# Turning the operands of a chunked RWKV scan with VectorE and GpSimd instead of TensorE

**Profile.** How to read it: one execution, slowest core, us unless ns; L and a number is a source line. 1 busy time by engine, 2 the same in 40 slices (tenths; PEclk the granted TensorE clock), 3 DMA queues, 4 the chain that set the end, 5 groups by cost and what they waited for, 6 DMA issues and landing times.

```text
span 2116.3 us, 35416 instructions
## 1 busy us (share of the span) xinstructions
PE 2065.4 (98%) x15034; PEld 1614.2 (76%) x15034; DVE 1109.4 (52%) x1804; ACT 810.2 (38%) x1371; POOL 330.5 (16%) x391
## 2 busy tenths in 40 slices
PE   8989999999999999998999999999999999999999
PEld 6857888888766699995778774558887777888887
DVE  4265444444657644445535765554554546666432
ACT  4364423232555422224323546654334443223221
POOL 0551000000304400002200016641231020000000
PEclk9999999999999999999999999999999999999999
DMA  5212232232342110000347210012332223332222
GB/s 183 76 39 89 93 99 91 94 95 90 100 152 80 60 43 4 4 4 24 103 123 261 80 51 1 1 66 94 100 105 95 70 90 92 98 99 91 92 92 85
DMA packets 46749, 174.94 MB, mean 83 GB/s; under 512 B 5071, under 2 KB 5583, under 8 KB 45824
## 3 DMA queue, kind: packets, MB, share of 16 engines
q1 hardware_dynamic: 43488, 154.12, 22.5%
q0 software_dynamic: 3104, 18.56, 2.7%
HBM read 166.30 MB, written 10.55 MB: 84 GB/s over the span
## 4 chain that ended last, share of the span: by engine, by line
PE 93%; DVE 3%; ACT 2%; issue 1%; DMA 0%; POOL 0%; SPq 0%; DVEq 0%; ACTq 0%
PE ps L301 22%; PE ps L302 22%; PE ps L306 22%; PE ps L2634 8%; PE ps L1426 2%; PE ps L1013 2%; PE ps L2647 2%; PE ps L1410 1%; PE ps L1690 1%; ACT arena L1521 1%; PE ps L1379 1%; DVE arena L1482 1%; DVE arena L1466 1%; PE ps L2055 1%; PE ps L1847 1%
## 5 line engine op out<-in xcount | busy, mean ns | idle before, releaser
L281 ACT ACTIVATE w_hi<-wring 128x1024 fp32r<-128x1024 f32 (+1 forms) x267 | 279.7, 1048 | 591.9 <-PE ps L306 568.1
L287 DVE TENSOR_TENSOR w_lo<-wring,w_hi 128x1024 fp32r<-128x1024 f32 (+1 forms) x267 | 329.6, 1235 | 231.4 <-ACT w_hi L281 230.0
L301 PE MATMUL ps<-ffn_input_hi,w_hi 128*128 128x512 f32 x352 | 139.5, 396 | 0.0
L302 PE MATMUL ps<-ffn_input_hi,w_lo 128*128 128x512 f32 x352 | 139.1, 395 | 0.0
L2634 PE MATMUL ps<-arena 64*64 64x64 f32 x3776 | 127.7, 219 | 3.6 <-issue 2.2
L2634 PEld LDWEIGHTS ps<-arena 64*64 64x64 f32 x3776 | 122.8, 135 | 10.7 <-issue 8.3
L2734 ACT ACTIVATE arena<-ps 128x512 f32<-128x512 f32 x94 | 56.1, 597 | 162.7 <-PE ps L2634 162.7
L1568 POOL TENSOR_TENSOR arena<-arena 128x512 f32<-128x512 f32 (+3 forms) x160 | 111.4, 721 | 31.8 <-DVE arena L1474 26.8
L301 PE MATMUL ps<-gate_input_hi,w_hi 128*128 128x512 f32 x256 | 106.1, 415 | 1.5 <-ACT gate_input_hi L830 1.5
L301 PE MATMUL ps<-mlp_input_hi,w_hi 128*128 128x512 f32 x256 | 101.6, 397 | 0.0
L301 PE MATMUL ps<-mlp_hi,w_hi 128*128 128x512 f32 x256 | 101.2, 395 | 0.0
(11 more groups left out here) (445 smaller groups left out, 4419.0 us busy)
## 6 DMA issues: line engine op xcount, KB each, us to landing
wring<-weights SPq DMA_DIRECT2D x276, 512.0 KB, 3.5
bias_wide_scratch<-bias_line_scratch POOLq DMA_DIRECT2D x1, 4096.0 KB, 24.5
arena<-bias_wide_scratch POOLq DMA_DIRECT2D x1, 4096.0 KB, 18.2
wring<-weights SPq DMA_DIRECT2D x8, 384.0 KB, 3.0
arena<-x_t SPq DMA_DIRECT2D x4, 512.0 KB, 7.4
xn_scratch<-arena POOLq DMA_DIRECT2D x1, 2048.0 KB, 7.4
x_scratch<-arena POOLq DMA_DIRECT2D x1, 2048.0 KB, 9.8
arena<-xn_scratch POOLq DMA_DIRECT2D x1, 2048.0 KB, 8.7
```

The lines of the kernel that those rows point to most:

```text
L281: act.activation(self.w_hi[:, m % SPLIT, 0:n], self.wring[:, g % RING, 0:n], ACT.Copy).then_inc(self.w_hi_ready, 1)
L287: dve.tensor_tensor(self.w_lo[:, m % SPLIT, 0:n], self.wring[:, g % RING, 0:n], self.w_hi[:, m % SPLIT, 0:n].bitcast(F32), ALU.subtract).t ...
L301: pe.matmul(out, hi[:, c, :], src.hi[:, at + c, :], start=(at + c == 0), stop=False)
L302: pe.matmul(out, lo[:, c, :], src.hi[:, at + c, :], start=False, stop=False)
```

**Timings so far.**

- median of three runs: 2117.74 us
- profiled execution, span: 2116.3 us
- TensorE matmul busy: 2065.4 us, 98%
- VectorE busy: 1109.4 us, 52%
- ScalarE busy: 810.2 us, 38%
- GpSimd busy: 330.5 us, 16%
- the chain that ended last: TensorE 93%, VectorE 3%, ScalarE 2%
- the scan's products (L2634): from 735.2 to 968.4 us

**Computes.**

```python
def rwkv7_scan(r, w, k, v, a, b):
    def step(state, inp):
        r_t, w_t, k_t, v_t, a_t, b_t = inp
        sa = jnp.einsum('bhvk,bhk->bhv', state, a_t)
        state = state * w_t[:, :, None, :] + sa[..., None] * b_t[:, :, None, :] + v_t[..., None] * k_t[:, :, None, :]
        return state, jnp.einsum('bhvk,bhk->bhv', state, r_t)
    s0 = jnp.zeros((B, H, N, N), jnp.float32)
    _, ys = lax.scan(step, s0, xs)
    return jnp.swapaxes(ys, 0, 1)
```

**Modification.** The 30 products with the identity and ScalarE's 30 copies of them are gone. For k, b and v of a chunk, VectorE transposes the tile [128, 8, 64] in blocks of 32x32, once into the output tile, where the diagonal blocks of each 64x64 matrix are then right, and once into a tile `turned`; GpSimd copies the two off-diagonal blocks of each head from there to each other's place, in four copies of 32 partitions by 8x32 elements. `turned` is one tile for all, so that each turn waits for the four copies of the turn before. For the inverse, one VectorE transpose suffices, since only its diagonal 32x32 blocks are filled. vn gets a second buffer. The turned tile and that buffer lie in `root_in` and `root_y`. The diff:

```diff
--- before.py
+++ after.py
@@ -2588,10 +2588,10 @@
 
 
 
-    PERIOD = (("next", "x"), ("now", "vn"), ("now", "k_ra0"), ("now", "k_ra1"), ("now", "mn"), ("now", "g"),
+    PERIOD = (("next", "x"), ("now", "k_ra0"), ("now", "k_ra1"), ("now", "g"),
               ("next", "b_ra0"), ("next", "b_ra1"), ("now", "m4"), ("now", "rhs"), ("next", "d2"), ("next", "d2t"),
-              ("now", "half"), ("now", "kn"), ("next", "d4"), ("next", "d2_dm0"), ("next", "d2_dm1"), ("now", "cross"),
-              ("next", "d8"), ("next", "m2"), ("now", "sa"), ("now", "bn"), ("next", "m3"), ("now", "bonus"), ("now", "y"),
+              ("now", "half"), ("next", "d4"), ("next", "d2_dm0"), ("next", "d2_dm1"), ("now", "cross"),
+              ("next", "d8"), ("next", "m2"), ("now", "sa"), ("next", "m3"), ("now", "bonus"), ("now", "y"),
               ("now", "z"))
     FIRST = ("x", "b_ra0", "d2", "d2t", "d4", "d2_dm0", "d2_dm1", "b_ra1", "d8", "m2", "m3")
 
@@ -2603,8 +2603,16 @@
         for c in range(-1, NCH):
             for which, step in self.PERIOD if c >= 0 else [("next", step) for step in self.FIRST]:
                 at = c if which == "now" else c + 1
-                if 0 <= at < NCH - (step in ("kn", "bn", "z")):
+                if 0 <= at < NCH - (step == "z"):
                     self.t[at][step] = k.take_aux()
+        self.turn_at = {}
+        for c in range(-1, NCH):
+            for name, at, wanted in (("k", c, 0 <= c < NCH - 1), ("b", c, 0 <= c < NCH - 1), ("v", c + 1, c + 1 < NCH)):
+                if wanted:
+                    self.turn_at[name, at] = len(self.turn_at)
+        self.turned = k.sem("scan_turned_blocks_ready")
+        self.swapped = k.sem("scan_swapped_blocks_ready")
+        self.inverse_turned = k.sem("scan_inverse_turned")
         self.state_ready = k.sem("scan_state_ready")
         self.one_plus_d = k.sem("scan_one_plus_d_ready")
         self.rkk_ready = k.sem("scan_rkk_ready")
@@ -2612,11 +2620,41 @@
     def chunk(self, ap, c):
         return ap[:, :, c * CH:(c + 1) * CH]
 
+    def in_tokens(self, name, c):
+
+        b = self.buf
+        return {"k": b["kn"], "b": b["bn"], "v": b["vn"][c % 2]}[name]
+
+    def wait_tokens(self, eng, name, c):
+        eng.wait_ge(self.swapped, 4 * (self.turn_at[name, c] + 1))
+
+    def turn(self, dve, name, c):
+
+        b, i = self.buf, self.turn_at[name, c]
+        src = self.chunk({"k": self.prep.rkv[1], "b": self.prep.bb, "v": self.prep.rkv[2]}[name], c)
+        if i:
+            dve.wait_ge(self.swapped, 4 * i)
+        dve.transpose(b["turned"], src)
+        dve.transpose(self.in_tokens(name, c), src).then_inc(self.turned, 1)
+
+    def swap(self, pool, name, c):
+
+        b, dst = self.buf, self.in_tokens(name, c)
+        pool.wait_ge(self.turned, self.turn_at[name, c] + 1)
+        for e in range(2):
+            for i, j in ((0, 1), (1, 0)):
+                src = b["turned"][(2 * e + i) * 32:(2 * e + i + 1) * 32, :, j * 32:(j + 1) * 32]
+                pool.tensor_copy(dst[(2 * e + j) * 32:(2 * e + j + 1) * 32, :, i * 32:(i + 1) * 32], src).then_inc(
+                    self.swapped, 1)
+
+    def gpsimd(self, pool):
+        for name, c in self.turn_at:
+            self.swap(pool, name, c)
+
     def tensor(self, pe):
         k, b = self.k, self.buf
-        r, kx, v = self.prep.rkv
+        r, kx, _ = self.prep.rkv
         aa, bb = self.prep.aa, self.prep.bb
-        ident = k.const("ident64")
 
         def cut(ap, p, e):
             return ap[e * HD:(e + 1) * HD, p, :]
@@ -2630,8 +2668,7 @@
                     ready(pe, p)
                 for e in range(2):
                     for i, (lhs, rhs) in enumerate(terms):
-                        right = ident[e * HD:(e + 1) * HD, :] if rhs is None else cut(rhs, p, e)
-                        mm = pe.matmul(cut(out, p, e), cut(lhs, p, e), right, start=(i == 0),
+                        mm = pe.matmul(cut(out, p, e), cut(lhs, p, e), cut(rhs, p, e), start=(i == 0),
                                        stop=(i == len(terms) - 1))
             mm.then_inc(k.aux_full, 1)
 
@@ -2657,8 +2694,8 @@
             now, nxt, more = c >= 0, n < NCH, 0 <= c < NCH - 1
             if now:
                 t = self.t[c]
-                ac, bc, kc, rc, vc = (self.chunk(x, c) for x in (aa, bb, kx, r, v))
-                x32, x64, rbt = b["x32"][c % 2], b["x64"][c % 2], b["rbt"][c % 2]
+                ac, kc, rc = (self.chunk(x, c) for x in (aa, kx, r))
+                x32, x64, rbt, vn = b["x32"][c % 2], b["x64"][c % 2], b["rbt"][c % 2], b["vn"][c % 2]
                 ra = lambda p, c=c: self.ra[:, :, p * S + c * CH:p * S + (c + 1) * CH]
             if nxt:
                 tn = self.t[n]
@@ -2666,22 +2703,22 @@
                 ra_n = lambda p, n=n: self.ra[:, :, p * S + n * CH:p * S + (n + 1) * CH]
                 product(tn["x"], (an_, bn_), ready=None if now else self.prep.wait_keys)
             if now:
-                product(t["vn"], (vc, None))
                 twin(t, "k_ra", kc, ra)
                 drained(t, "m3")
-                product(t["mn"], (b["ml1"], None))
                 product(t["g"], (x32, b["ml1"]))
             if nxt and now:
                 twin(tn, "b_ra", bn_, ra_n)
             elif nxt:
                 product(tn["b_ra0"], (bn_, an_))
             if now:
-                drained(t, "mn", "g")
+                pe.wait_ge(self.inverse_turned, c + 1)
+                drained(t, "g")
                 product(t["m4"], (b["mn"], b["g"]))
-                drained(t, "k_ra0", "k_ra1", "vn")
+                drained(t, "k_ra0", "k_ra1")
+                self.wait_tokens(pe, "v", c)
                 if c:
                     pe.wait_ge(self.state_ready, c)
-                product(t["rhs"], (b["akt"], b["vn"]), *([(ac, b["z"])] if c else []))
+                product(t["rhs"], (b["akt"], vn), *([(ac, b["z"])] if c else []))
             if nxt:
                 drained(tn, "x", "b_ra0", *(["b_ra1"] if now else []))
                 product(tn["d2"], (b["dt"], b["d"]))
@@ -2689,8 +2726,6 @@
             if now:
                 drained(t, "m4", "rhs")
                 product(t["half"], (b["ml0"], b["rhs"]))
-            if more:
-                product(t["kn"], (kc, None))
             if nxt:
                 drained(tn, "d2", "d2t")
                 product(tn["d4"], (b["d2t"], b["d2"]))
@@ -2708,8 +2743,6 @@
             if now:
                 drained(t, "cross")
                 product(t["sa"], (b["ml0"], b["cross"]))
-            if more:
-                product(t["bn"], (bc, None))
             if nxt:
                 drained(tn, "d8", "m2")
                 product(tn["m3"], (b["d8"], b["me0"]))
@@ -2719,10 +2752,10 @@
                 pe.matmul(k.aux(t["bonus"]), k.const("head_sum"), row(b["rkk"]), start=True, stop=True).then_inc(
                     k.aux_full, 1)
                 drained(t, "sa", *([] if c else ["b_ra1"]))
-                product(t["y"], *([(b["z"], rc)] if c else []), (b["sa"], rbt), (b["vn"], b["rkt"]))
+                product(t["y"], *([(b["z"], rc)] if c else []), (b["sa"], rbt), (vn, b["rkt"]))
             if more:
-                drained(t, "bn", "kn")
-                product(t["z"], (b["bn"], b["sa"]), (b["kn"], b["vn"]))
+                self.wait_tokens(pe, "b", c)
+                product(t["z"], (b["bn"], b["sa"]), (b["kn"], vn))
 
     def scalar(self, act):
 
@@ -2738,8 +2771,6 @@
             now, nxt, more = c >= 0, c + 1 < NCH, 0 <= c < NCH - 1
             if now:
                 t = self.t[c]
-                copy(t["vn"], b["vn"])
-                copy(t["mn"], b["mn"])
                 copy(t["g"], b["g"])
                 copy(t["rhs"], b["rhs"])
             if nxt:
@@ -2748,16 +2779,12 @@
                 copy(tn["d2t"], b["d2t"])
             if now:
                 copy(t["half"], b["half"])
-            if more:
-                copy(t["kn"], b["kn"])
             if nxt:
                 copy(tn["d4"], b["d4"])
             if now:
                 copy(t["cross"], b["cross"])
             if nxt:
                 copy(tn["d8"], b["d8"])
-            if more:
-                copy(t["bn"], b["bn"])
             if now:
                 copy(t["y"], self.chunk(self.prep.rkv[0], c))
 
@@ -2791,6 +2818,10 @@
                 x = src(tn["x"])
                 dve.tensor_tensor(b["d"], x, mask("diag16"), ALU.mult)
                 done(dve.tensor_tensor(b["x32"][n % 2], x, mask("off16"), ALU.mult), tn["x"])
+            if more:
+                if c == 0:
+                    self.prep.wait_scaled(dve)
+                self.turn(dve, "k", c)
             if now:
                 t = self.t[c]
                 for half in range(2):
@@ -2818,6 +2849,10 @@
             if now:
                 summed(t["m4"], "ml0", "ml1", t["m3"])
                 self.weigh(dve, c)
+            if more:
+                if c == 0:
+                    self.prep.wait_keys(dve, 7)
+                self.turn(dve, "b", c)
```

(8 more changed lines are left out.)

**Effect.** New time over old: 0.9874, so faster.

The changed kernel takes 2092.42 us, the median of four runs (2088.6 to 2094.15), beside 2119.52 us (2115.32 to 2121.91) for the kernel before: a ratio of 0.9874, 95% interval 0.9859 to 0.989, or 27.1 us less. The profiled executions differ by 24.8 us, 2116.3 and 2091.5 us. Over the 13 runs of the kernel before that accompany the experiments its median is 2117.43 us (2113.18 to 2122.71), and beside that the changed kernel takes 25.0 us less; the gain is known to a few microseconds, and the trace gives it more closely.

The account below looks back on a forecast made before the run. TensorE was taken to bound the kernel in the scan; 28.2 us of removed products less 5 us of returning waits gave 23 us saved, 2094.5 us, range 2089 to 2105.

Parts of the forecast that it names:

- Each product is worth its pitch, 0.94 us: TensorE in the scan: products of 16 small matmuls run back to back, so removing 30 x 0.94 us saves 28.2 us.
- ScalarE's copies were nobody's wait: ScalarE in the scan: it loses 30 copies that nobody was short of.
- Seven transposes at the 0.69 us of an addition fit: VectorE, each chunk: seven added transposes cost 4.8 us, making 18 us busy of some 25.
- the slack that the order of work was said to leave: VectorE: the longest burst before a product needing it grows by 1.4 us; the order of work leaves about that much.
- GpSimd's copies at up to 1.6 us each, 20 us a chunk, just fit: GpSimd, each chunk: twelve quarter copies of 256 elements, priced from a 719 ns row for 112 elements, still fit.
- Slower because of GpSimd: GpSimd's cross-partition copies take over 2.4 us each and set the chunk's length; time near 2130 us; chance of slower 0.04.
- Waits give back 0.5 us a chunk and 1 us in the prologue, 5 us in all: Scan: short waits that removed products covered return, some 0.2 to 0.9 us each; 4 us over chunks plus the prologue.
- The d4 product was expected to wait for the copy of d2t: TensorE in a chunk: d4 now follows where a removed product stood and needs that copy, costing some 0.2 to 0.9 us.
- the wait of m3: TensorE in a chunk: m3 moves up to about 857.3, before the me0 sum ends at 858.24; some 0.2 to 0.9 us.
- About 1 us is lost in the prologue: Prologue, before the scan's chunks: v's turn stands ahead of the last sum, costing about 1 us.

**Why the prediction was right, and where it was off.**

The forecast was 2094.5 us (2089 to 2105); 2092.4 us were measured. It was right about what bounds the scan and what a product is worth; the waits that come back were priced at more than twice what they are, and the cost of GpSimd's copies at four times. The main cause of the gain: TensorE is busy without a break through the scan's steady chunks, and 30 of its products, 0.933 us each, 28.0 us in all, were taken off it. With these products put back and read by nothing, ScalarE's full copies still gone and the transposes still made elsewhere, the kernel took 2119.8 us, 1.0003 of the time before (0.9991 to 1.0015).

- *Each product is worth its pitch, 0.94 us, since products run back to back.* Right. A chunk shrank from 28.40 to 24.89 us, and the last one, where two products went and no wait came, by 1.87 us.
- *ScalarE's copies were nobody's wait.* Right: banks freed by copies of 8 columns instead of 512 changed nothing, 28.40 us a chunk either way. This was seen with the products in place.
- *Seven transposes at the 0.69 us of an addition fit.* Right for the steady chunks: they took 0.67 to 0.71 us, and VectorE was busy 16.84 us in 25. In chunk 0 the slack that the order of work was said to leave fell short by 0.4 us, at d2. The Trainium skill, "Vector Engine (DVE) Microarchitecture Reference", section 3.8, says that the transpose is pipelined to one element per cycle and lane; the trace agrees, transposes of 512 elements a lane taking 669 to 711 ns and elementwise rows of that size 684 to 692. The room is small, though: with every transpose made twice a chunk took 25.75 us, and the kernel 2102.8 us.
- *GpSimd's copies at up to 1.6 us each, 20 us a chunk, just fit.* The conclusion held, the size was far off. The figure of 719 ns was read as that of a copy of 112 elements in another stage. It is the mean of four shapes: 379 ns for 112 elements, 590 for 240, 828 for 368 and 1079 for 496, all of 128 partitions, so that the nearest shape gives about 0.6 us for 256 (an estimate). The new copies, of 32 partitions, took 394 ns, 1.75 us for four, 4.72 us in a 25 us window. Slower because of GpSimd was therefore never near: with three times as many copies a steady chunk stayed at 24.9 us, and the scan lost 2.1 us, in chunk 0.
- *Waits give back 0.5 us a chunk and 1 us in the prologue, 5 us in all.* This is the term that was mis-sized. The scan gave back 28.0 - 26.0 = 2.0 us: 0.22 us in each of the six chunks between the first and the last, 1.3 us, and 0.7 us in chunk 0. Two steps failed. The d4 product was expected to wait for the copy of d2t; that copy's recorded end lies 0.04 us behind the place where d4 could start (877.87 and 877.83 in the trace before), and d4's own copy follows half's after 0.95 us instead of 0.93 (863.46 and 862.51 us), so at most 0.02 us were lost. And the wait of m3 was priced at up to 0.9 us, because the sum that ends at 858.24 us was taken for the one into me0. It is the next, sa's. In the trace before, two rows of this line of VectorE start 0.91 us apart, and the first, 856.64 to 857.33 us, is the one that m3 needs. Read rightly, m3 moves up to 857.24 and waits for 857.33 and a short hand-over, 0.1 us from the sum's recorded end to m3's start: the 0.2 us that were measured. With the bonus product moved into that gap a chunk took 24.68 us.
- *About 1 us is lost in the prologue, where v's turn stands ahead of the last sum.* The size came close by luck, the place was wrong. The prologue lost nothing: that sum starts 1.25 us after m3 before (752.57 and 753.82) and 1.26 us after it now (752.32 and 753.58). The 0.7 us were lost in chunk 0: 0.4 us by d2, which waited for VectorE's evictions, with k's first turn and the transpose of the inverse ahead of them, and 0.2 us by m3 as in the other chunks. That these two turns held the evictions up is read from the rows; no run takes them out alone.

The forecast of 23 us and the 26.0 us of the two scans differ by the 3 us of overpriced waits. The medians give 27.1 us, or 25.0 us beside the 13 later runs of the kernel before; both lie within the interval of the ratio (23 to 30 us), and neither difference from 26.0 has a cause that the runs show.

**What to carry to other kernels.**

Where one engine is busy without a break over a stretch, a piece of its work moved elsewhere is worth its full pitch, less the waits that it had covered; go through the products that now follow each other and ask for each what it waits for and when that ends, and check by position in program order which of several rows of one line it is. Busy share does not give the room on the receiving engine: VectorE, busy 67% of a chunk, had under a microsecond of slack at one point of it, so that doubling its transposes made the chunk 0.86 us longer. Ask for a group's rows by shape before a mean is carried over to another shape. A small product with no inputs from the chain, such as the bonus here (it sums r times k times a weight over each head), is a filler that can be put where a removed one left a gap.

**What the runs showed of the hardware.**

In the changed kernel's scan no copy of GpSimd runs beside a VectorE row with two operands in SBUF, and the 88 copies took 386 to 398 ns. With GpSimd copying three times as much, some do meet, and then mostly GpSimd pays. Of that kernel's timeline:

```profile
862.04 0.68 DVE L2906 TENSOR_TENSOR arena<-arena 128x512 f32<-128x512 f32 x1
862.08 0.91 POOL L2650 COPY arena<-root_in 32x256 f32<-32x256 f32 x1
...
862.75 0.77 DVE L2907 TENSOR_TENSOR arena<-arena,vecs_sb 128x512 f32<-128x512 f32 x1
```

The copy at 862.08, begun beside the product of two SBUF operands at 862.04, took 905 ns in place of 394; another, beside such a row at 860.83, took 873 ns. Copies beside transposes (one operand) and beside rows that read PSUM took 0.39 or 0.40 us. On VectorE's side one line got slower. In the window 790 to 940 us, of the kernel with tripled copies:

```profile
L2907 DVE TENSOR_TENSOR arena<-arena,vecs_sb 128x512 f32<-128x512 f32 x6 | 4.5, 756 | 0.2
...
L2906 DVE TENSOR_TENSOR arena<-arena 128x512 f32<-128x512 f32 x6 | 4.1, 684 | 0.0
```

and of the changed kernel:

```profile
L2904 DVE TENSOR_TENSOR arena<-arena,vecs_sb 128x512 f32<-128x512 f32 x6 | 4.2, 692 | 0.2
...
L2903 DVE TENSOR_TENSOR arena<-arena 128x512 f32<-128x512 f32 x6 | 4.1, 684 | 0.0
```

The row that begins while the long copy is under way went from 692 to 756 ns in the mean, 770 ns in the chunks with such a copy and 691 in the last, which has none. The row ahead of it, with two SBUF operands as well but begun before that copy, stayed at 684 ns, and the transpose of the inverse, with one such operand, took 712 ns after 711. The Trainium skill, "GPSIMD Engine Reference", section "Key points", names contention of GpSimd with VectorE instructions that have two SBUF inputs; these rows agree with it, and show 0.5 us of it on GpSimd's side of each meeting and under 0.1 us on VectorE's.

TensorE's granted clock was 1.00 of full speed, the level of 2.4 GHz, in the window 850 to 875 us of all six kernels. The page of the kernel before has 9 tenths or more in each of its slices of 53 us, but shorter windows show a dip at the scan's start: 0.66 from 740 to 750 us before, and 0.58 from 739.8 to 748 us in the changed kernel, with 1.00 on both sides of it; there TensorE was for the most part at 1.2 GHz, after it had stood idle for 2.75 us. Over 735 to 772 us this makes 0.91 before and after, and 0.95 in the kernel with the bonus product first and in the one with doubled transposes. In the former the dip was over by 743 us (0.57 from 739 to 743, 1.00 from 743 to 748), and its scan took 205.4 us where seven chunks shorter by 0.21 us would give 206.6. So about a microsecond of chunk 0 and the prologue can differ between two executions, and only the steady chunks are compared to a hundredth here. What made the difference between 0.91 and 0.95 was not tried.
